# Placing the weight-times-value matmuls of a stick-breaking attention stage: in one block per two batches, or two steps at a time inside the cumulative-sum loop

**Trace summary.** How to read it: one execution, slowest core, us unless ns; L and a number is a source line. 1 busy time by engine, 2 the same in 40 slices (tenths; PEclk the granted TensorE clock), 3 DMA queues, 4 the chain that set the end, 5 groups by cost and what they waited for, 6 DMA issues and landing times. The chain is left out here.

```text
span 2788.1 us, 44280 instructions; the slowest of 8 cores (2772.4 to 2788.1 us)
## 1 busy us (share of the span) xinstructions
PE 1902.8 (68%) x15408; PEld 970.9 (35%) x15408; DVE 1827.6 (66%) x2433; ACT 1564.1 (56%) x914; POOL 171.2 (6%) x213
## 2 busy tenths in 40 slices
PE   3999666995637767766676676776676676425088
PEld 1444222442313334333333333333333333224033
DVE  2445342013338888888889888888989898645244
ACT  1444324334217777777777778777787777524000
POOL 0111100000100000000000000000000000000054
PEclk8999878997769999999999999999999999855599
DMA  5565532444041112111111111211111121030693
GB/s 162 186 206 198 174 96 69 152 149 157 27 115 43 58 43 63 41 54 52 46 56 48 43 52 57 61 50 51 48 56 48 41 63 46 20 110 1 201 311 121
DMA packets 234231, 249.29 MB, mean 89 GB/s; under 512 B 16576, under 2 KB 192704, under 8 KB 233376
## 3 DMA queue, kind: packets, MB, share of 16 engines
q1 hardware_dynamic: 219568, 199.00, 23.8%
q0 software_dynamic: 12336, 39.07, 3.6%
q10 hardware_dynamic: 2112, 8.39, 0.8%
HBM read 196.88 MB, written 49.55 MB: 88 GB/s over the span
## 5 line engine op out<-in xcount | busy, mean ns | idle before, releaser
L572 PE MATMUL b_B<-b_Lp,b_cb 128*128 128x512 bf16 x2240 | 683.1, 380 | 462.1 <-DVE b_zs L580 457.6
L580 DVE TENSOR_TENSOR b_zs<-b_B,b_zs 128x512 f32<-128x512 f32 x1120 | 769.1, 687 | 187.9 <-PE b_B L572 130.9
L561 DVE COPY b_zs<-b_zA 128x1024 f32<-128x1024 f32 (+1 forms) x592 | 683.7, 1157 | 25.1 <-PE b_zA L553 24.1
L566 ACT ACTIVATE b_Lp<-b_zs 128x4096 bf16<-128x4096 f32 (+2 forms) x160 | 509.6, 3190 | 190.3 <-DVE b_zs L561 189.4
L585 ACT ACTIVATE b_W<-b_zs 128x4096 bf16<-128x4096 f32 (+2 forms) x160 | 509.4, 3189 | 155.1 <-DVE b_zs L580 154.1
L572 PEld LDWEIGHTS b_B<-b_Lp,b_cb 128*128 128x128 bf16 x2240 | 157.8, 96 | 806.8 <-issue 795.2
L547 PE MATMUL b_zA<-b_QT,b_KTr 128*128 128x128 bf16 x4480 | 363.3, 220 | 48.8 <-DMA b_KTr<-kt_d 39.2
L547 PEld LDWEIGHTS b_zA<-b_QT,b_KTr 128*128 128x128 bf16 x4480 | 305.5, 98 | 201.1 <-issue 66.1
L141 PE MATMUL ps<-xwo,wt 128*128 128x512 bf16 x1024 | 237.7, 395 | 8.5 <-DVE wt L276 7.7
L296 DVE SCALAR_TENSOR_TENSOR xw<-xs,nwt,R 128x512 bf16<-128x512 f32 (+1 forms) x168 | 110.0, 726 | 100.9 <-ACT R L207 100.9
L141 PE MATMUL ps<-xw,Wk 128*128 128x512 bf16 (+1 forms) x608 | 143.1, 395 | 22.4 <-DVE Wk L276 9.7
(11 more groups left out here) (75 smaller groups left out, 1411.8 us busy)
## 6 DMA issues: line engine op xcount, KB each, us to landing
b_KTr<-kt_d SPq DMA_DIRECT2D x144, 256.0 KB, 3.9
b_Vr<-v_d SPq DMA_DIRECT2D x144, 256.0 KB, 3.3
xs<-hT SPq DMA_DIRECT2D x16, 2048.0 KB, 14.7
wst<-w_in SPq DMA_DIRECT2D x33, 512.0 KB, 4.7
kt_d<-kto POOLq DMA_DIRECT2D x64, 128.0 KB, 7.0
v_d<-vo POOLq DMA_DIRECT2D x16, 512.0 KB, 10.4
xs<-hTo SPq DMA_DIRECT2D x4, 2048.0 KB, 10.8
g_d<-fo POOLq DMA_DIRECT2D x16, 512.0 KB, 5.5
```

The lines of the kernel that those rows point to most:

```text
L561: S.op("dve", lambda e: e.tensor_copy(out=zs[:, bi % NZ, j * 1024 + lo:j * 1024 + hi], in_=zA[:, si % 2, lo:hi]), reads=[("zA", si % 2)], ...
L566: S.op("act", lambda e: e.activation(out=bview(Lp, bi % 3, bi), in_=bview(zs, bi % NZ, bi), func=AF.Softplus), reads=[("zs", bi % NZ, j) f ...
L572: S.op("pe", lambda e: e.matmul(B[:, c * 512:(c + 1) * 512], lhsT=lhs, rhs=Lp[:, bi % 3, j * 1024 + c * 512:j * 1024 + (c + 1) * 512], sta ...
L580: S.op("dve", lambda e: e.tensor_tensor(out=zv, in0=B[:, c * 512:(c + 1) * 512], in1=zv, op=ALU.add), reads=[("B", c), ("zs", bi % NZ, j)] ...
```

**Old kernel.**

- time, median of 3: 2790.64 us
- profiled execution, its own time: 2789.64 us
- its span on the slowest core (core 5): 2788.1 us
- spans of the 8 cores: 2772.4 to 2788.1 us
- TensorE matmul busy: 1902.8 us, 68%
- VectorE busy: 1827.6 us, 66%
- ScalarE busy: 1564.1 us, 56%
- 1000 to 1500 us (attention): TensorE / VectorE / ScalarE busy: 349.69 / 437.31 / 388.57 us
- granted TensorE clock in that stretch: 1.00

**Task.**

```python
def one_block(args):                     # one block of 128 queries
    qb, qp = args
    z = jnp.einsum('bhqd,bhkd->bhqk', qb, k) * scale
    visible = (kpos[None, :] < qp[:, None]) & key_ok[None, :]
    log_1m = jnp.where(visible, jax.nn.log_sigmoid(-z), 0.0)
    later = lax.cumsum(log_1m, axis=3, reverse=True) - log_1m
    w = jnp.where(visible, jnp.exp(jax.nn.log_sigmoid(z) + later), 0.0)
    return jnp.einsum('bhqk,bhkd->bhqd', w.astype(v.dtype), v)
```

**Change tried.** The AV of a batch no longer stands in a block. After each step of the cumulative-sum loop up to two steps of AV are issued, for batches at least two before the current one whose W is already in the program. The loads of keys and values for the batch five later, which follow a batch's AV as before, move with it; if a load that the loop needs has not been issued yet, AV is issued ahead of the loop until it has. What is left at the end is issued there. No arithmetic changes.

```diff
+        loaded = set()
+
         def e_load(bi):
+            loaded.add(bi)
...
         lp_next, w_next, av_next = 1, 0, 0
+        av_state = {"b": 0, "j": 0}
+
+        def flush_av(bi, nmax):
+            n_ = 0
+            while n_ < nmax and av_state["b"] < w_next and av_state["b"] <= bi - 1:
+                b_ = av_state["b"]
+                e_AV(batches[b_][av_state["j"]])
+                av_state["j"] += 1
+                n_ += 1
+                if av_state["j"] == len(batches[b_]):
+                    if b_ + NR < nbt:
+                        e_load(b_ + NR)
+                    av_state["b"] += 1
+                    av_state["j"] = 0
+
         for bi in range(nbt):
+            if bi + 2 < nbt:
+                while (bi + 2) not in loaded:
+                    flush_av(bi + 2 - NR + 1, 1)
             nxt = list(batches[bi + 2]) if bi + 2 < nbt else []
...
                     e_cum(si, c, negRest, False)
                     if idx + 1 < len(bt):
                         e_cum(bt[idx + 1], c, negTri, True)
+                flush_av(bi - 1, 2)
             for sj in nxt:
                 e_zA(sj)
                 e_zs(sj)
-            while av_next < w_next and av_next <= bi - 1:
-                for si in batches[av_next]:
-                    e_AV(si)
-                if av_next + NR < nbt:
-                    e_load(av_next + NR)
-                av_next += 1
...
-        while av_next < nbt:
-            for si in batches[av_next]:
-                e_AV(si)
-            av_next += 1
+        flush_av(nbt + 1, 10 ** 6)
```

**Effect.** The edit saved 3.5% of the run time.

The changed kernel took 0.9649 of the time of the kernel before (95% interval 0.9637 to 0.966): 2791.97 us before (median of 10), 2693.46 to 2696.61 us after, so about 98 us less. Half of the executions of the changed kernel, and some in two of the experiments, ran with one or both dies at a lower granted clock (2767 to 2779 us for the changed kernel); ratios, times and readings here leave them out, and the profiled execution of the changed kernel, slowed so on cores 4 to 7, is read on core 2 of the other die, beside core 2 of the kernel before.

The account below looks back on a forecast made before the run. The prediction took VectorE to bound the attention stage. Of about 121 us of its waits at AV blocks it took 110 as gone: 2790.6 - 110 gives about 2680 us, range 2655 to 2715 us.

Parts of the forecast that it names:

- The main cause: At the AV block in the attention stage: 64 matmuls (1.98 us) ahead of the next negTri make VectorE wait 1.73 us.
- That a chunk fits into idle time: In a step without AV, TensorE idles 0.69 us before negRest, so a chunk of 16 matmuls, about 0.5 us, fits.
- The step that was mis-sized: what remains: Attention stage: of about 121 us, 110 go; the rest stays at one-step batches and masked scores between query blocks.
- 70 periods times 1.73 us: Attention stage of about 1,500 us: about 70 periods, each with one 1.73 us VectorE wait at the AV block, 121 us.
- That it could end slower: Chunks do not fit idle time: about 300 each hold VectorE up 0.5 us, 150 us paid for 121, about 2820 us; slower 0.03.

**Why the prediction was right, and where its sum was off.**

Terms used here: AV is the multiplication of the attention weights by the values on TensorE, 8 matmuls for a full step; a running sum is what TensorE adds up over the keys and VectorE then adds to the scores; up to four steps form a batch, and the batch boundary is where one batch gives way to the next. The stage goes through pairs of query blocks, and the last batch of a pair has one step.

**The main cause.** VectorE bounds the attention stage, and it stood idle because up to 64 AV matmuls (1.98 us) lay on TensorE ahead of the running sum that VectorE needed next. Counted add by add in VectorE's timeline on core 2 of the kernel before, 64 of its waits for a running sum stood behind such blocks and came to 112.8 us: 36 of 1.73 us, 14 of 2.26 to 2.96 us, and 14 of 0.2 to 1.4 us. In the changed kernel, which issues AV in chunks of 16 matmuls behind that running sum, the same adds waited 7.6 us. The stage is 95.9 us shorter, and the kernel took 0.9649 of its time. The prediction named this cause, and its range of 2655 to 2715 us (around 2680) holds the 2694 us measured.

On why the order decides: the Trainium skill, page "PSUM — Partial Sum Buffer", section "Engine vs sequencer instructions", says that the queues of the other engines are first in, first out and that TensorE's matmuls start and complete in program order. The trace agrees: in the kernel before, the running sum behind the block that began at 1801.10 us started at 1803.01 us, though the softplus that it reads had been finished at 1799.20 us.

```profile
1803.01 0.60 PE L572 MATMUL b_B<-b_Lp,b_cb 128*128 128x512 bf16 x2
```

**That a chunk fits into idle time: right, by more than was claimed.** The prediction set the chunk at 0.5 us against 0.69 us of idle TensorE; it took 0.64 us. What decides is how far the scores behind it can slip before VectorE's copy wants them. Blocks of three sizes behind the running sum give it: 32 matmuls of 1.08 us cost VectorE nothing, 48 of 1.53 us cost 0.33 us, 64 of 1.98 us cost 0.78 us. So the free time there, the time that TensorE can be busy with AV before VectorE waits, is 1.98 - 0.78 = 1.53 - 0.33 = 1.20 us, which the trace of before shows too (scores done 1.25 us ahead of their copy). At the batch boundary, ahead of the running sum, 64 matmuls cost 1.73 us and 32 cost 0.83 us: 0.25 us are free.

**Place or smallness or lag?** Place and smallness together. One uncut block moved one step earlier, behind the running sum, took 0.9861 of the time of before, so place alone, in this form, gave about 39 of the 98 us. AV cut to 32 matmuls and as late as in the change, but left at the boundary, took 2809 us, no less than the 2794 us of before on that chip, so neither the lag nor cutting in two gave anything there. Behind the running sum the cutting gave the rest: 0.9711 with 32 matmuls, 0.9649 with 16. In a regular step 32 are small enough, since 1.08 us lies below the 1.20 us. Chunks of 16 ahead of the running sum were not run.

**The step that was mis-sized: what remains.** The prediction reckoned 70 periods times 1.73 us, 121 us, and let 11 us of it stay between query blocks. The 121 is near the 112.8 us behind AV blocks in part by luck: there were 36 waits of 1.73 us and not 70, and 28 of other sizes made up most of the rest. Of the 112.8 us, 105.2 went. One such add where one pair of query blocks gives way to the next, in the kernel before, in the changed kernel, and with AV almost left out (three traces):

```profile
950.73 0.69 DVE L580 TENSOR_TENSOR b_zs<-b_B,b_zs 128x512 f32<-128x512 f32 x1 [2.86 <-PE b_B L572]
...
951.84 1.49 DVE L583 TENSOR_TENSOR b_zs<-b_B,b_zs 128x512 f32<-128x512 f32 x2 [0.85 <-PE b_B L575]
...
950.36 1.49 DVE L583 TENSOR_TENSOR b_zs<-b_B,b_zs 128x512 f32<-128x512 f32 x2 [1.00 <-PE b_B L575]
```

What is left of such a wait is not AV's. The other 17.8 us of waits for running sums (such as 0.24 and 0.84 us, where one pair of query blocks gives way to the next) did not stand behind AV at all, and were 20.8 us after. All that stayed is 28.5 us, and 28.7 us when AV is almost left out.

What the sum left out is a new cost. In the batch of one step between query blocks TensorE makes the masked scores of a whole batch in a row after the step. The AV block of before stood behind them; a chunk of the changed kernel stands ahead of them and delays their copies:

```profile
1890.61 0.64 PE L605 MATMUL b_O<-b_W,b_Vr 128*64 128x128 bf16 x16
...
1892.34 1.23 DVE L564 COPY b_zs<-b_zA 128x1024 f32<-128x1024 f32 x1 [1.05 <-PE b_zA L556]
```

The waits of the score copies went from 9.8 to 22.2 us. Without AV they were 10.7 us, and with chunks of 32 matmuls 40.8 us, which is why such chunks made the kernel slower (2715 us) although the regular steps hid them. So the waits for running sums fell by 102.1 us, those of the copies rose by 12.4 us, and 98 us were gained in place of 110. To put the chunk of those batches behind the masked scores was not tried.

**That it could end slower: no.** The fear was 0.5 us paid at each chunk. With AV almost gone the kernel took 2684 us, 0.9597 of before against 0.9649: all that AV costs now is about 14 us, for 162 us of TensorE work.

**What to carry to other kernels.**

Where one engine bounds a loop, ask of each piece of side work on another engine what stands behind it in the queue and when the bounding engine wants that; measure the free time at each place (here 0.25 us at the batch boundary, 1.20 us inside the step) and cut the side work to fit the larger one. Before multiplying one wait by a number of periods, list the waits one by one with what stood ahead of each: the list of before sums to 130.6 us, of which 112.8 us stood behind AV and 105.2 us could be removed. Look apart at the irregular parts of the loop, where the free time may be zero.

**What was not expected of the hardware.**

Cutting the AV has a price on TensorE, which idle time paid here. 16, 32, 48 and 64 of these matmuls took 0.64, 1.08, 1.53 and 1.98 us, so each 16 more take about 0.45 us and each separate chunk about 0.19 us more. The ends of matmuls are modelled in this profile and overlap what follows: from the start of a chunk of 16, 32 or 64 to the start of the matmuls behind it, 0.57, 1.01 and 1.92 us passed, which leaves about 0.12 us for each chunk. So four chunks hold up the matmuls behind them by 2.28 us in all where one block held them up by 1.92 us.
